# The retention values' chunk from seven half-size products, with its additions among the page scores

**Trace summary.** How to read it: one execution, slowest core, us unless ns; L and a number is a source line. 1 busy time by engine, 2 the same in 40 slices (tenths; PEclk the granted TensorE clock), 3 DMA queues, 4 the chain that set the end, 5 groups by cost and what they waited for, 6 DMA issues and landing times.

```text
span 893.3 us, 16408 instructions
## 1 busy us (share of the span) xinstructions
PE 846.5 (95%) x5448; PEld 555.9 (62%) x5448; DVE 609.1 (68%) x1165; ACT 293.7 (33%) x721; POOL 249.1 (28%) x353
## 2 busy tenths in 40 slices
PE   8999999999989999999999999998999998888998
PEld 4588568844455556885688865556445444444786
DVE  1388889979667756823849595926777775688752
ACT  5211111113365452024101111434556564756100
POOL 0000222220034440340434433001334345356100
PEclk9999999999999999999999999999999997999999
DMA  9234755686444459653324323030212234023211
GB/s 343 98 119 167 235 194 191 213 322 150 111 145 146 162 165 338 237 164 106 102 90 151 116 84 101 6 93 17 67 52 60 73 97 136 1 79 102 98 49 48
DMA packets 82237, 116.63 MB, mean 131 GB/s; under 512 B 21006, under 2 KB 45790, under 8 KB 81838
## 3 DMA queue, kind: packets, MB, share of 16 engines
q1 hardware_dynamic: 61824, 78.87, 26.7%
q0 software_dynamic: 10688, 28.36, 10.6%
q10 hardware_dynamic: 9648, 8.41, 2.9%
HBM read 107.65 MB, written 11.36 MB: 133 GB/s over the span
## 4 chain that ended last, share of the span: by engine, by line
PE 74%; DVE 14%; ACT 5%; issue 3%; POOL 1%; DMA 1%; POOLq 1%; SPq 0%; ACTq 0%; DVEq 0%
PE ps L869 26%; PE ps L852 12%; PE ps L1170 5%; PE ps L1176 4%; PE ps L861 4%; PE ps L1193 4%; PE ps L1357 2%; PE ps L1368 2%; DVE work L2387 2%; PE ps L1233 2%; DVE arena L2196 2%; DMA wring<-w_in 1%; DVE ps L2385 1%; PE ps L1210 1%; PE ps L1066 1%
## 5 line engine op out<-in xcount | busy, mean ns | idle before, releaser
L791 POOL TENSOR_TENSOR z<-z,work 128x1024 f32<-128x1024 f32 (+1 forms) x64 | 80.1, 1254 | 151.5 <-DVE work L2395 151.1
L1738 ACT ACTIVATE z<-ps,work 128x512 f32<-128x512 f32 (+3 forms) x128 | 66.3, 524 | 72.8 <-DVE work L2387 69.6
L852 PE MATMUL ps<-wring,arena 128*128 128x512 f32 x192 | 84.4, 595 | 1.5 <-DMA wring<-w_in 1.5
L370 POOL DMA_DIRECT2D arena<-cache_sb_k x64 | 34.4, 537 | 165.3 <-DVE work L1916 126.0
L2196 DVE TENSOR_TENSOR arena<-ps,consts 64x256 f32<-64x256 f32 x136 | 57.4, 422 | 19.9 <-PE ps L1210 17.8
L852 PEld LDWEIGHTS ps<-wring,arena 128*128 128x128 f32 x192 | 35.8, 190 | 43.8 <-issue 42.1
L2387 DVE TENSOR_REDUCE work<-ps 128x1 f32<-128x512 f32 (+3 forms) x128 | 56.9, 486 | 2.2
L1357 PEld LDWEIGHTS ps<-consts,z 128*128 128x128 f32 x320 | 36.1, 145 | 35.1 <-issue 22.8
L1176 PE MATMUL ps<-z,wring 128*128 128x512 f32 x128 | 56.6, 595 | 0.0
L1193 PE MATMUL ps<-arena,wring 64*128 64x512 f32 (+3 forms) x256 | 53.4, 494 | 2.9 <-ACT z L1738 2.9
L1357 PE MATMUL ps<-consts,z 128*128 128x128 f32 x320 | 50.4, 290 | 5.7 <-POOL z L791 3.0
(11 more groups left out here) (360 smaller groups left out, 1607.0 us busy)
## 6 DMA issues: line engine op xcount, KB each, us to landing
wring<-w_in SPq DMA_DIRECT2D x12, 2048.0 KB, 9.9
arena<-cache_sb_k POOLq DMA_DIRECT2D x64, 256.0 KB, 3.4
arena<-cache_sb_v SPq DMA_DIRECT2D x64, 256.0 KB, 3.7
wring<-w_out SPq DMA_DIRECT2D x3, 2048.0 KB, 7.9
arena<-cache_sel_k SPq DMA_DIRECT2D x64, 64.0 KB, 1.8
consts<-aux SPq DMA_DIRECT2D x1, 2315.5 KB, 16.9
xres<-x_prompt SPq DMA_DIRECT2D x4, 512.0 KB, 10.6
wring<-w_in SPq DMA_DIRECT2D x2, 1024.0 KB, 9.5
```

What stands on the lines that cost most here:

```text
L791: nc.gpsimd.tensor_tensor(P_u(n), P_u(n), bc(coef(n).unsqueeze(2), [P, 2, (NT - n % NT) * P]), ALU.mult).then_inc(n_scaled, 1)
L852: mm = pe.matmul(ps[:, t, 0:width], stat, mov, start=(k == 0), stop=(k == KT - 1))
L1738: nc.scalar.activation(P_u(n)[:, u], ps[:, 2 * (n % 2) + u, 0:(t + 1) * P], ACT.Exp, bias=nmax(n)[:, u:u + 1], accum_out=dens(n)[:, u:u + ...
```

**Old kernel.**

| | us |
|---|---|
| median of 3 runs | 900.52 |
| lowest and highest run | 897.45, 901.88 |
| the profiled execution | 894.92 |
| its span | 893.3 |
| TensorE (PE) busy, whole span | 846.5 (95%) |
| VectorE (DVE) busy, whole span | 609.1 (68%) |
| ScalarE (ACT) busy, whole span | 293.7 (33%) |
| GpSimd (POOL) busy, whole span | 249.1 (28%) |

**Task.**

```python
def _layer0(x, pos, s0, sb_past, norm_g, w_in, ret_gn_g, sb_qn_g, sb_kn_g, w_out):
    z = _rmsnorm(x, norm_g) @ w_in              # (tokens, 1024) @ (1024, 4096)
    rq, rk, rv, rg, sq, sk, sv, sg = jnp.split(z, 8, axis=-1)
    rq, rk = _rope(rq, pos), _rope(rk, pos)
    o_ret, s_new = _retention(rq, rk, rv, s0)   # S_t = gamma S_{t-1} + k_t^T v_t, o_t = q_t S_t
    o_ret = _head_groupnorm(o_ret, ret_gn_g)
    sq, sk = _rmsnorm(sq, sb_qn_g), _rmsnorm(sk, sb_kn_g)
    k_all, v_all = sk, sv                       # for samples: 8 pages of 128 cached tokens ahead of them
    o_sb = _sb_attention(sq, k_all, v_all, pos) # stick-breaking, strictly causal
    mix = jnp.concatenate([o_ret * silu(rg), o_sb * silu(sg)], axis=-1)
    return x + mix @ w_out, s_new, sk, sv
```

**Modification.** The chunk RV (number 6) enters `FAST`, in weight buffer 0. Its sums t1 and t2 are kept in the section of z that RG fills later, and t3 and t4 in the same places once the products that read t1 and t2 (p5 and p6) are done. Its four sums and four additions stand on VectorE among the page scores 49 to 63. RG's tiles wait for the copies and additions of RV that free their PSUM banks, and the turning of the samples' rows on TensorE (`rs_turn`) moves from behind RG's first tile to behind its second. The ordinary RV chunk's four copies of a whole tile on ScalarE become four copies of half-size results.

```diff
-            FAST = {1: (1, "in0"), 2: (0, "in0"), 4: (0, "in0"), 5: (1, "in0"), 8: (0, "out0"), ...
+            FAST = {1: (1, "in0"), 2: (0, "in0"), 4: (0, "in0"), 5: (1, "in0"), 6: (0, "in0"), 8: (0, "out0"), ...
...
             def w_sums(n, name):
...
-                at = {"in0": ((RG * HW, RG * HW + HC, RV * HW, RV * HW + HC)[i] if n == RK else RK * HW + i * HC), ...
+                at = {"in0": ((RG * HW, RG * HW + HC, (RG if n == RV else RV) * HW, (RG if n == RV else RV) * HW + HC)[i] if n in (RK, RV) else RK * HW + i * HC), ...
...
                 pe.wait_ge(w_loaded[RG % 2], 16 * (RG // 2 + 1))
+                pe.wait_ge(*free_at(RV, "p7"))
+                pe.wait_ge(*added_at(RV, "p7"))
                 for t in range(NT):
+                    if t == NT - 1:
+                        pe.wait_ge(*added_at(RV, "p4"))
                     project_tile(RG, RG % 2, t, xnT_ready, 0)
-                    if t == 0:
+                    if t == 1:
                         rs_turn()
...
+                    if n == RV and name in ("t3", "t4"):
+                        dve.wait_ge(*done_at(n, {"t3": "p5", "t4": "p6"}[name]))
...
                 add_part(RK, "p4")
-                page_scores(49, 64)
+                w_sum(RV, "t1")
+                w_sum(RV, "t2")
+                page_scores(49, 51)
+                add_part(RV, "p2")
+                page_scores(51, 53)
+                w_sum(RV, "t3")
+                page_scores(53, 55)
+                w_sum(RV, "t4")
+                page_scores(55, 57)
+                add_part(RV, "p3")
+                page_scores(57, 59)
+                add_part(RV, "p7")
+                page_scores(59, 61)
+                add_part(RV, "p4")
+                page_scores(61, 64)
```

More of the change, by code:

```diff
@@ L444, in build @@
             HC = CH // 2
-            FAST = {1: (1, "in0"), 2: (0, "in0"), 4: (0, "in0"), 5: (1, "in0"), 8: (0, "out0"), 9: (1, "out0"), 11: (1, "in1"), 12: (0, "in1"), 16: (1, "out1"), 17: (0, "out1")}
+            FAST = {1: (1, "in0"), 2: (0, "in0"), 4: (0, "in0"), 5: (1, "in0"), 6: (0, "in0"), 8: (0, "out0"), 9: (1, "out0"), 11: (1, "in1"), 12: (0, "in1"), 16: (1, "out1"), 17: (0, "out1")}
             FAST_NO = {n: c for c, n in enumerate(FAST)}
@@ L516, in w_sums @@
                 i, stage = ["t1", "t2", "t3", "t4"].index(name), FAST[n][1]
-                at = {"in0": ((RG * HW, RG * HW + HC, RV * HW, RV * HW + HC)[i] if n == RK else RK * HW + i * HC), "out0": (RK * HW, RK * HW + HC, SV * HW, SV * HW + HC)[i], "in1": GATE + i * HC, "out1": i * HC}[stage]
+                at = {"in0": ((RG * HW, RG * HW + HC, (RG if n == RV else RV) * HW, (RG if n == RV else RV) * HW + HC)[i] if n in (RK, RV) else RK * HW + i * HC), "out0": (RK * HW, RK * HW + HC, SV * HW, SV * HW + HC)[i], "in1": GATE + i * HC, "out1": i * HC}[stage]
                 return z[:, 0:NHP, at:at + HC]
```

**Predicted.** It took TensorE, then VectorE's chain to the copies, as the bound: TensorE 3.5 us earlier, VectorE 2.7 us later, a wait of some 5 us, row products about 1 us later, sum about +0.5 us: 901.0 us, between 897.0 and 904.5.

**Outcome.** New time over old: 1.0046, so close to no change.

| | before | after |
|---|---|---|
| median, us (17 runs each) | 898.41 | 901.86 |
| lowest and highest run | 894.61, 902.75 | 900.68, 904.92 |
| span of the profiled execution | 893.3 | 899.1 |
| TensorE (PE) busy | 846.5 | 848.1 |
| VectorE (DVE) busy | 609.1 | 615.9 |

The ratio is 1.0046, with a 95% interval of 1.0033 to 1.0059: some 4 us slower (the medians differ by 3.45 us). The time lies in the predicted range, and the ratio within half a per cent, though its interval reaches beyond that; the likeliest case had been +0.5 us. The spans of the two profiled executions differ by 5.8 us, more than the medians do: the one before the change took 894.92 us, 3.5 us under its kernel's median. So the medians give the size and the traces the places.

What follows compares the result with a forecast made beforehand.

Steps and rivals of the forecast that it cites:

- the predicted range: Whole kernel: a time between 897.0 and 904.5 us, around 901.0 us.
- within half a per cent: Whole kernel: time changes by at most half a per cent either way, chance 0.74; faster 0.11, slower 0.15.
- the likeliest case: Whole kernel: the saving goes into a new wait, sum about +0.5 us, 901.0 us.
- TensorE's saving: Values' chunk on TensorE: seven half-size products do seven eighths of 27.7 us, 3.5 us less; gates' chunk ends at 235.1 us.
- How much VectorE's work slips: Last page scores on VectorE: 7.6 us added, some 4.9 us absorbed in page waits, scores end 2.7 us later.
- Where the saving goes: Before the first stick-breaking score: copies land near 240.7 us and TensorE waits some 5 us for them.
- The other case that it named: State update: a transfer ends its wait, copies slip under a microsecond, 1 to 2 us stay gained; faster had chance 0.11.
- The mis-sized step: Gates' row products behind the first score: about 1 us later than before, the whole sum about +0.5 us.
- The strongest other way: VectorE's added work: none absorbed, all 7.6 us reach the copies, time 905.5 us; slower had chance 0.15.

**Why the forecast was right, and what it mis-sized.**

The main cause of the measured ratio of 1.0046: the stick-breaking attention cannot start before VectorE has copied the first turned queries and keys, these copies stand behind the page scores and the samples' state update, and eight more operations among the page scores push them 3.05 us back, so that TensorE stands idle for 6.42 us ahead of its first product of this attention, the first score. With the copies alone moved ahead of the state update, and all the added work kept, the kernel took 896.78 us, 0.9975 of before in place of 1.0046.

The hit in microseconds is in part luck: the forecast of 901.0 us added 0.5 us to 900.52 us, the median of three runs, and the median of 17 before the change is 898.41 us. The forecast change was a seventh of the 3.45 us between the medians.

- **TensorE's saving.** Forecast 3.5 us for seven products in place of eight. Measured: the values' chunk took 24.4 in place of 27.7 us, 3.3 us less. Right.
- **How much VectorE's work slips.** Forecast: of 7.6 us of sums and additions, 4.9 us fall into waits for pages, so the scores end 2.7 us later. Measured: the waits went from 3.37 and 1.58 us to 0.79 and 0.92 us, so 3.2 us were absorbed and the copies slipped by 3.05 us (the scores' end by 3.5). Nearly right in sum, though 1.7 us of the page waits stayed; this execution had also come to the stage some 0.4 us earlier.
- **Where the saving goes.** Forecast: into a new wait of some 5 us ahead of the first score, which comes 2.2 us later (240.7 against 238.5). Measured: a wait of 6.42 us, and 2.63 us later. The mechanism was right (with the forecast's own ends of 240.7 and 235.1 us the wait comes to 5.6 us). The other case that it named, that a transfer and not VectorE ends the state update's wait and 1 to 2 us stay gained, did not come: this transfer is issued behind the last score and slid with the scores (VectorE still waited 1.22 us for it).
- **The mis-sized step.** The forecast let the gates' row products, which TensorE does right behind that score, "come about 1 us later than before", and summed to +0.5 us. By its own numbers the score comes 2.2 us later, and the row products with it; ScalarE, which takes them over behind its first softplus, had come to them 0.9 us after they were done, so some 1.3 us would have been left. Measured: ScalarE waited 2.28 us for them and took them 3.82 us later. What failed is that everything behind the wait was priced at full clock. TensorE's granted clock fell to 0.50 during its 6.42 us of idleness and stayed there until about 247 us; the first score took 0.80 in place of 0.49 us and the row products 3.60 in place of 1.93 us, 1.98 us together. The Trainium skill, "TensorE: Matmul & The Clock Gate", section "What's actually happening", says that TensorE's default state is throttled and activity releases it, with two levels, 1.2 and 2.4 GHz; the trace agrees (0.50 after the idle time, then 1.00). With six useless products in the wait and nothing else changed, the row products took 1.93 us and the kernel 899.49 us, a ratio of 1.0017 in place of 1.0046: by these medians over half of the loss went away with the idleness. Of this, 1.98 us are seen in the trace; how much of the rest is clock and how much the varying page transfers is not settled.
- **The strongest other way.** The forecast's bad case was that the waits absorb none of VectorE's added work, 905.5 us. It did not come: 3.2 us were absorbed, and the loss grew by the clock instead.
- **What the saving was worth.** With VectorE's eight operations left out, and TensorE's seven products kept, the kernel took 900.17 us (1.0019), and with three useless products in the short wait that was left 898.20 us (1.0001). No gain over before is shown in either: VectorE's copies had ended 0.6 us ahead of TensorE before the change, so TensorE had almost nothing to win at the first score. With VectorE's operations alone, and ordinary products, the kernel took 902.13 us (1.0038).

What stays open: why the kernel without VectorE's work has a median 2 us above the one with three useless products added. Their intervals overlap; the mean granted clock of their ten executions each was 0.985 and 0.987, which points to the clock, but no trace shows where it fell. Open too is how much of the 5.8 us between the two profiled spans is the change. The traces lie 3.85 us apart at 262 us, and the other 2 us come from a second fall of the clock and from the wait for the last page of cached values, which differ from trace to trace.

**What to carry to other kernels.**

Work taken off the busiest engine is worth at most the time by which the next chain is ahead of it where the two meet: here TensorE was 95% busy, and VectorE's chain ended 0.6 us ahead of it, against 3.3 us saved. Before paying for TensorE time with VectorE time, find the first instruction at which TensorE takes something from VectorE, and see what stands ahead of it in VectorE's queue that could stand behind. A new wait on TensorE costs more than the delay itself if the clock falls in it, here 1.98 us more; useless products in it brought the kernel from 901.86 to 899.49 us.

**What was not expected of the hardware.**

The fall of the clock is not a fixed price of a wait. A wait of 1.41 us for VectorE at the start of layer 1 was followed by a full clock in the kernel before:

```profile
420.00:430.00 10.00, 8.59 (x39) 1.00 0.10 27
```

and the same wait by a fallen one in the kernel with the copies ahead of the state update:

```profile
420.00:430.00 10.00, 8.59 (x34) 0.83 0.10 27
```

Likewise a wait of 1.88 us in the stick-breaking steps: the clock was 1.00 behind it before the change (280 to 284 us) and 0.58 in the changed kernel (284 to 288 us), while a wait of 2.94 us in the kernel without VectorE's added work was followed by 1.00. Single executions of one kernel spread (894.6 to 902.8 us before the change), and with them their clock: among 29 executions of the kernel before, the fastest (894.85 us) had a mean granted clock of 0.992 and the slowest (902.23 us) 0.984. So the gap between two profiled spans is no measure of a change of half a per cent.
